# Last feed-forward part of a streaming encoder step: the down product by tokens, the final norm along rows

## What was changed

In the last feed-forward part the down product puts 128 tokens on the output partitions: the split activations (AH, AL, now scaled by 0.5) are the stationary side, the weights move in widths of 512, and three token tiles of 1024 features fill six banks of PSUM. Each bank starts with four transposes of X, so that the residual is in the sum. The weights come in 11 chunks of two whole rows of tiles. The last two chunks are multiplied for tiles 0 and 1 first, then for tile 2, half by half. The final norm sums squares along the rows on ScalarE, straight from PSUM, and scales with gains that are loaded as rows; each tile is stored as rows. The old end (sums on GpSimd and TensorE, spread product, scaling of eight tiles) is gone.

```diff
 N_NORMS = 3 * DEPTH + 1
-STORES = 2 + KD
+STORES = 2 + TT + 1
...
             Y = sb("Y", [P, KD, T], F32, r)
-            spread = sb("spread", [P, TT, P], F32, r)
+            ys = sb("ys", [P, 4, 4], F32, r)
+            offset_x2 = sb("offset_x2", [P, 48], F32, r)
             X2H = sb("X2H", [P, KD, T], F32R, r)
...
+        y_rows = Y[:, :, :].rearrange("p k n -> p (k n)").rearrange("p (t n) -> p t n", t=TT)
+        y_acc = ((down_ps[0], down_ps[1]), (norm_ps, misc_ps), (gate_ps[0], up_ps[0]))
+        y_squares = [x[:, :, :].rearrange("p e n -> p (e n)")[:, 0:HN] for x in (gs, si)]
...
                 self.first, self.last = c0 == 0, s + 1 == N_NORMS - 1
+                self.down_width = SLOT if self.last else HALF * P
+                self.a_scale = 0.5 if self.last else 1.0
...
+            def gain_rows(self):
+                return RAW[:, (self.c1 + N_DOWN - 2) % 2, 0:D_MODEL]
...
+                if self.last:
+                    for c in range(N_DOWN):
+                        load(sp, self.c1 + c, (self.c1 + c) % 2, [((0, D_MODEL), self.wd[:, 2 * c:2 * c + 1, :]),
+                                                                  ((D_MODEL, 2 * D_MODEL), self.wd[:, 2 * c + 1:2 * c + 2, :])])
+                    sp.wait_ge(lo_done, self.c1 + N_DOWN - 1)
+                    sp.dma_start(self.gain_rows(), a["g_rows"]).then_inc(sem("g_rows_in"), 16)
+                    return
                 with sp.Fori(0, KD) as m:
...
+                if self.last:
+                    self.pe_down_rows(pe)
+                    return
                 down_pair(0, True)
                 with pe.Fori(1, KD // 2) as i:
                     down_pair(i, False)
+            def pe_down_rows(self, pe):
+                def products(c, t, half, stop):
+                    s = (self.c1 + c) % 2
+                    ps = y_acc[t][half]
+                    for f in (0, 1):
+                        kk, at = 2 * c + f, f * D_MODEL + half * HN
+                        if t == 0 and half == 0:
+                            pe.wait_ge(self.al_done, self.n0 + kk + 1)
+                        ah, al = AH[:, kk, t * P:(t + 1) * P], AL[:, kk, t * P:(t + 1) * P]
+                        wh, wl = WH[:, s, at:at + HN], WL[:, s, at:at + HN]
+                        pe.matmul(ps[:, :], ah, wh, start=False, stop=False)
+                        pe.matmul(ps[:, :], ah, wl, start=False, stop=False)
+                        mm = pe.matmul(ps[:, :], al, wh, start=False, stop=(stop and f == 1))
+                    return mm
+                for t in range(TT):
+                    if t == TT - 1:
+                        pe.wait_ge(self.scaled, self.n0 + KF - 1)
+                        pe.wait_ge(self.act_done, self.n0 + KF - 1)
+                    for half, ps in enumerate(y_acc[t]):
+                        for k in range(HN // P):
+                            pe.matmul(ps[:, k * P:(k + 1) * P], X[:, half * (HN // P) + k, t * P:(t + 1) * P], ident[:, :],
+                                      start=(k == 0), stop=False, is_transpose=True)
+                for c in range(N_DOWN - 2):
+                    pe.wait_ge(lo_done, self.c1 + c + 1)
+                    for t in range(TT):
+                        for half in (0, 1):
+                            mm = products(c, t, half, False)
+                    mm.then_inc(multiplied, 1)
+                for c in (N_DOWN - 2, N_DOWN - 1):
+                    pe.wait_ge(lo_done, self.c1 + c + 1)
+                    for t in range(TT - 1):
+                        for half in (0, 1):
+                            mm = products(c, t, half, c == N_DOWN - 1)
+                        if c == N_DOWN - 1:
+                            mm.then_inc(sem("y_acc"), 1)
+                for half in (0, 1):
+                    products(N_DOWN - 2, TT - 1, half, False)
+                    products(N_DOWN - 1, TT - 1, half, True).then_inc(sem("y_acc"), 1)
...
-                        act.activation(tile(AH, n), au[:, j, :], ACT.Copy).then_inc(self.ah_done, 1)
+                        act.activation(tile(AH, n), au[:, j, :], ACT.Copy, scale=self.a_scale).then_inc(self.ah_done, 1)
...
                     act.wait_ge(sem("eps_set"), 1)
                     act.activation(root_y[:, 0:1], root_y[:, 3:4], ACT.Sqrt).then_inc(sem("y_rooted"), 1)
-                    with act.Fori(0, KD - 1) as m:
-                        split(m, 0, HALF * P)
-                        split(m, 1, HALF * P)
+                    for c in range(self.c1 + 2, self.c1 + N_DOWN):
+                        split_hi(act, c, c % 2, c // 2, SLOT)
                     return
...
-                        dve.tensor_tensor(tile(AL, n), au[:, j, :], tile(AH, n).bitcast(F32), ALU.subtract).then_inc(self.al_done, 1)
+                        if self.last:
+                            dve.scalar_tensor_tensor(tile(AL, n), au[:, j, :], self.a_scale, tile(AH, n).bitcast(F32),
+                                                     ALU.mult, ALU.subtract).then_inc(self.al_done, 1)
+                        else:
+                            dve.tensor_tensor(tile(AL, n), au[:, j, :], tile(AH, n).bitcast(F32), ALU.subtract).then_inc(self.al_done, 1)
...
-                gate_pair(KF // 2 - 1, (HALF * P, HALF * P))
+                gate_pair(KF // 2 - 1, (self.down_width, self.down_width))
+                if self.last:
+                    for c in range(self.c1 + 2, self.c1 + N_DOWN):
+                        split_lo(dve, c, c % 2, SLOT)
+                    return
...
-                norm_sums_pool(pool, self.s + 1, tiles=KD - 1 if self.last else KD)
-        def end_pe(pe):
-            sums = norm_ps[:, T:T + TT]
-            def keep_busy(n):
-                for _ in range(n):
-                    pe.matmul(gate_ps[0][:, 0:P], ones[:, :], ones[:, :], start=True, stop=True)
-            pe.wait_ge(sem("acc"), KD * N_NORMS - 1)
-            keep_busy(5)
-            pe.wait_ge(sem("sq_last"), 1)
+                if not self.last:
+                    norm_sums_pool(pool, self.s + 1)
+        def end_act(act):
             for t in range(TT):
-                pe.matmul(sums[:, t:t + 1], acc[:, t * P:(t + 1) * P], ones[:, 0:1], start=True, stop=False)
-                mm = pe.matmul(sums[:, t:t + 1], sq[:, 1, t * P:(t + 1) * P], ones[:, 0:1], start=False, stop=True)
-            mm.then_inc(sem("sum_done"), 1)
-            keep_busy(4)
+                for half in (0, 1):
+                    act.wait_ge(sem("y_acc"), t + 1 if t < TT - 1 else TT + half)
+                    act.activation(y_squares[half], y_acc[t][half][:, :], ACT.Square, accum_out=ys[:, half, t:t + 1]).then_inc(sem("y_sq"), 1)
+                act.wait_ge(sem("y_sq"), 2 * t + 2)
+                act.wait_ge(sem("y_bias"), t + 1)
+                act.activation(ys[:, 3, t:t + 1], ys[:, 1, t:t + 1], ACT.Sqrt, bias=ys[:, 2, t:t + 1], scale=1.0 / D_MODEL)\
+                    .then_inc(sem("y_root"), 1)
+            act.wait_ge(sem("y_gained"), 1)
+            act.wait_ge(sem("y_inverse"), TT)
+            act.activation(y_rows[:, TT - 1, 0:HN], y_rows[:, TT - 1, 0:HN], ACT.Copy, scale=ys[:, 3, TT - 1:TT]).then_inc(sem("y_scaled"), 1)
+            act.wait_ge(sem("y_scaled"), 1)
+            act.dma_start(out["y"][(TT - 1) * P:T, 0:HN], y_rows[:, TT - 1, 0:HN]).then_inc(sem("stored"), 16)
+        def end_dve(dve):
+            gain_rows = last_ffn.gain_rows()
+            dve.wait_ge(sem("g_rows_in"), 16)
             for t in range(TT):
-                pe.wait_ge(sem("y_spread"), t + 1)
-                mm = pe.matmul(misc_ps[:, t * P:(t + 1) * P], ones[:, :], spread[:, t, :], start=True, stop=True)
-            mm.then_inc(sem("y_root_in"), 1)
-        def end_act(act):
-            act.wait_ge(sem(f"x_ready{N_NORMS - 1}"), KD)
-            act.activation(sq[:, 1, :], X[:, KD - 1, :], ACT.Square).then_inc(sem("sq_last"), 1)
-            act.wait_ge(sem("sum_done"), N_NORMS)
-            act.wait_ge(sem("y_rooted"), 1)
-            act.activation(root_y[:, 0:TT], norm_ps[:, T:T + TT], ACT.Sqrt, bias=root_y[:, 3:4], scale=1.0 / D_MODEL)\
-               .then_inc(sem("y_rooted"), 1)
-        def end_dve(dve):
-            dve.wait_ge(sem("y_rooted"), 2)
-            dve.reciprocal(root_y[:, 0:TT], root_y[:, 0:TT]).then_inc(sem("y_inverse"), 1)
-            dve.wait_ge(sem("y_inverse"), 1)
-            for t in range(TT):
-                dve.tensor_scalar(spread[:, t, :], ident[:, :], root_y[:, t:t + 1], None, ALU.mult).then_inc(sem("y_spread"), 1)
-            dve.wait_ge(sem("y_root_in"), 1)
-            for m in range(KD):
-                dve.scalar_tensor_tensor(Y[:, m, :], X[:, m, :], gain(FINAL_GAIN + m), misc_ps[:, 0:T],
-                                         ALU.mult, ALU.mult).then_inc(sem("y_done"), 1)
+                dve.wait_ge(sem("y_sq"), 2 * t + 1)
```

(33 more changed lines are left out.)

## The computation

```python
def rmsnorm(x, g):
    xf = x.astype(jnp.float32)
    y = xf * lax.rsqrt(jnp.mean(xf * xf, axis=-1, keepdims=True) + EPS)
    return (y * g.astype(jnp.float32)).astype(x.dtype)

def swiglu(h, wg, wu, wd):
    return (jax.nn.silu(h @ wg) * (h @ wu)) @ wd

def ffn_half(x, g, wg, wu, wd):
    return x + 0.5 * swiglu(rmsnorm(x, g), wg, wu, wd)

def reference(...):
    xp, xs = x_prompt, x_sample
    for i in range(DEPTH):
        f1 = (norm_ffn1[i], w_ffn1_gate[i], w_ffn1_up[i], w_ffn1_down[i])
        xp = ffn_half(xp, *f1)
        xs = ffn_half(xs, *f1)
...
        xp = xp + mp
        xs = xs + ms
        f2 = (norm_ffn2[i], w_ffn2_gate[i], w_ffn2_up[i], w_ffn2_down[i])
        xp = ffn_half(xp, *f2)
        xs = ffn_half(xs, *f2)
    y_prompt = rmsnorm(xp, norm_final)
    y_sample = rmsnorm(xs, norm_final)
...
```

## Where the time went without the edit

| | |
|---|---|
| median of 3 runs | 1635.82 us |
| profiled execution: time, span | 1635.74 us, 1634.0 us |
| busy: PE, DVE, ACT, GpSimd | 1616.1, 818.5, 619.0, 263.3 us |
| chain that ended last, PE's share | 96% |
| DMA | 236.44 MB, mean 145 GB/s |
| one split of (mostly) 2048 columns: ACT, DVE | 1.692, 2.042 us |

### One profiled run, no edit

The page is one execution under the profiler, slowest core; times in us unless marked ns, Lnnn a source line. Parts: engine busy times, 40 slices in busy tenths (PEclk is TensorE's granted clock), DMA queues, the critical chain, the costliest instruction groups (busy, mean ns, idle before and its releaser), DMA issues.

```text
span 1634.0 us, 24798 instructions
## 1 busy us (share of the span) xinstructions
PE 1616.1 (99%) x9414; PEld 1562.7 (96%) x9414; DVE 818.5 (50%) x974; ACT 619.0 (38%) x773; POOL 263.3 (16%) x247
## 2 busy tenths in 40 slices
PE   9999999989999999999999999999999999999998
PEld 9999999968999999999999999898989899999998
DVE  6544344764364443445444344574747485444333
ACT  6333332464354442324444223324243354443321
POOL 0111022521121110221111032102020211111031
PEclk9999999999999999999999999999999999999999
DMA  7444344545244443444444345565565754444342
GB/s 203 123 128 128 111 127 131 168 151 179 60 113 125 128 128 107 130 137 134 122 121 124 106 127 191 185 223 210 204 228 186 246 180 130 122 124 126 106 125 91
DMA packets 344032, 236.44 MB, mean 145 GB/s; under 512 B 8432, under 2 KB 313264, under 8 KB 343856
## 3 DMA queue, kind: packets, MB, share of 16 engines
q1 hardware_dynamic: 343840, 235.75, 47.8%
q10 hardware_dynamic: 144, 0.04, 0.0%
HBM read 214.82 MB, written 20.94 MB: 144 GB/s over the span
## 4 chain that ended last, share of the span: by engine, by line
PE 96%; DVE 2%; ACT 1%; DMA 1%; SPq 0%; issue 0%; DVEq 0%; ACTq 0%
PE bank L158 27%; PE bank L159 27%; PE bank L160 27%; PE bank L1481 1%; PE bank L1480 1%; PE bank L1479 1%; PE bank L345 1%; PE bank L1546 1%; PE bank L1516 1%; PE bank L933 1%; PE bank L1587 1%; PE bank L903 1%; PE bank L907 1%; DMA kt<-kpeT_dram 0%; PE bank L1505 0%; DVE XL L170 0%
## 5 line engine op out<-in xcount | busy, mean ns | idle before, releaser
L128 ACT ACTIVATE WH<-RAW 128x2048 fp32r<-128x2048 f32 (+2 forms) x195 | 329.5, 1692 | 583.5 <-PE bank L160 549.4
L135 DVE TENSOR_TENSOR WL<-RAW,WH 128x2048 fp32r<-128x2048 f32 (+2 forms) x195 | 397.9, 2042 | 277.1 <-ACT WH L128 276.9
L158 PE MATMUL bank<-XH,WH 128*128 128x384 f32 x1376 | 462.9, 336 | 0.0
L160 PE MATMUL bank<-XH,WL 128*128 128x384 f32 x1376 | 459.8, 334 | 0.0
L159 PE MATMUL bank<-XL,WH 128*128 128x384 f32 x1376 | 459.7, 334 | 0.0
L158 PEld LDWEIGHTS bank<-XH,WH 128*128 128x128 f32 x1376 | 258.3, 188 | 4.1 <-issue 2.0
L159 PEld LDWEIGHTS bank<-XL,WH 128*128 128x128 f32 x1376 | 258.4, 188 | 1.0
L160 PEld LDWEIGHTS bank<-XH,WL 128*128 128x128 f32 x1376 | 258.3, 188 | 0.0
L160 PE MATMUL bank<-AH,WL 128*128 128x384 f32 x704 | 235.1, 334 | 0.0
L158 PE MATMUL bank<-AH,WH 128*128 128x384 f32 x704 | 235.1, 334 | 0.0
L159 PE MATMUL bank<-AL,WH 128*128 128x384 f32 x704 | 235.1, 334 | 0.0
(11 more groups left out here) (259 smaller groups left out, 1767.8 us busy)
## 6 DMA issues: line engine op xcount, KB each, us to landing
RAW<-w_ffn_gate_dram SPq DMA_DIRECT2D x86, 512.0 KB, 3.9
RAW<-w_ffn_up_dram SPq DMA_DIRECT2D x86, 512.0 KB, 5.1
RAW<-w_ffn_down_dram SPq DMA_DIRECT2D x64, 384.0 KB, 4.0
RAW<-w_ret_in_dram SPq DMA_DIRECT2D x48, 512.0 KB, 4.7
RAW<-w_ffn_down_dram SPq DMA_DIRECT2D x64, 320.0 KB, 3.3
st<-state_ret_dram SPq DMA_DIRECT2D x32, 512.0 KB, 7.1
new_state_sample_dram<-st SPq DMA_DIRECT2D x32, 512.0 KB, 6.6
RAW<-w_ret_out_dram SPq DMA_DIRECT2D x16, 512.0 KB, 4.0
```

Of the source, the lines that this page charges most:

```text
L128: ins = act.activation(dst(WH), src, ACT.Copy)
L135: ins = dve.tensor_tensor(dst(WL), src, dst(WH).bitcast(F32), ALU.subtract)
L158: pe.matmul(ps, wh, xh, start=first, stop=False)
L160: return pe.matmul(ps, wl, xh, start=False, stop=last)
```

## A guess before measuring

The prediction took the last feed-forward part to be bound by TensorE: a down stage 0.6 us longer and a tail 6.5 us shorter, net 5.9 us saved, give 1630.0 us, range 1628.2 to 1632.0.

## On the chip

Run time stayed within half a per cent, down by 0.34%.

The changed kernel takes 1630.31 us (median of 7 runs, 1630.03 to 1631.41) where the kernel before takes 1635.82 us (7 runs, 1635.22 to 1636.58): 5.5 us less, a ratio of 0.9966 with a 95% interval of 0.9955 to 0.9977. The span of the profiled execution falls from 1634.0 to 1628.8 us.

The account below looks back on a forecast made before the run.

Parts of the forecast that it names:

- the place where the time comes from: Tail after TensorE's last product: 4.6 to 5.0 us against 11.4, so 6.5 us saved, net 5.9.
- The down stage gets slightly longer: TensorE in the down stage: 2.6 us of new transposes against products 2.0 us cheaper, together 0.6 us longer.
- products that get 2.0 us cheaper: Down stage: 528 products of 384 columns, 91.8 us, become 396 of 512 columns, 89.8 us.
- Pricing a transpose: Start of the down product: six transposes take 0.66 us from first start to next group, so 24 take 2.6 us.
- The path behind the last product: After TensorE's last product: square, root, reciprocal, scaling, handovers and store, 4.6 to 5.0 us in all.
- the store too short: End of the kernel: the last store was taken at 2.5 us, as in the kernel before.
- The order of the last two chunks: End of the down stage: the last two chunks leave 5.4 us of other tokens' work before the final tile's sums.
- The strongest way to the other side: Down stage: longer load, split, product chain stalls TensorE about 1 us at ten chunk boundaries, about 1640 us; slower 0.03.
- The splits of 2048 columns: Wider chunks in the down stage: about 1.7 us on ScalarE, 2.0 on VectorE, within TensorE's 8.2 us; no stall.

## Afterwards

### Why the prediction was right, and where a term was off

**The main cause.** The time that fell is the time behind the last product of TensorE: 11.36 us before, 5.20 us after, in a total that fell by 5.5 us (1635.82 to 1630.31 us). It is short because the squares, roots and scalings of two token tiles, and the squares of half of the last one, run while TensorE still multiplies. With nothing changed but that all squares wait for the last product, the kernel took 1635.30 us and the stretch grew to 10.05 us: the gain was gone, although the column sums over partitions, the spread product and the eight scalings of the old end were still absent. So 4.85 of the 6.16 us are this overlap, and 1.31 us the rest, the dropped work less the longer store. The prediction named this as the place where the time comes from: it forecast 6.5 us saved here and 5.9 us in all, 1630.0 us; 6.16 us were saved here and 5.5 us in all.

**The down stage gets slightly longer: right in direction, 0.3 us short.** The forecast was 0.6 us more, from 24 transposes at 2.6 us and products that get 2.0 us cheaper. The transposes took 2.62 us; with them left out the kernel took 1628.02 us, and the stage was the 89.81 us of the products alone. The 396 products of 512 columns took 89.82 us against a forecast of 89.8. What was mis-sized is the stage in the kernel before: it was read as 91.8 us from a window that began 0.3 us early, while its 528 products of 384 columns took 91.53 us. The saving on products is therefore 1.71 us, and the stage grew by 0.91 us.

**Pricing a transpose.** One transpose's record lasts about 0.27 us, but the transposes start 0.109 us apart (2.62 us for 24). The prediction priced them by their starts, at 2.6 us. By the records the sum would have been 24 x 0.27 = 6.5 us, and the forecast gain 2.0 us instead of 5.9. The record of the transposes (duration min, median, max in ns):

```profile
L456 PE MATMUL bank<-ident,X x24: 270/272/273, 1531.0 to 1533.5; 128*128 128x128 f32 x24
```

The Trainium skill, page "TensorE: Matmul & The Clock Gate", section "Part 4: PE-mode transpose", states about 275 ns for a 128 x 128 transpose of bf16 in one kernel's context. This trace agrees for the record of one (272 ns, in float32), and shows that back to back the price is 0.109 us.

**The path behind the last product: computing right, the store too short.** The forecast was 4.6 to 5.0 us in all: 2.1 to 2.5 us of computing and 2.5 us of store, as long as in the kernel before. The computing, from the last product to the end of the last scalings, took 2.04 us. The store took 3.16 us, and this is the term that missed. The amount is not the reason. The two traces from the last scaling to the end, before and then after (each digit is the busy share of the DMA engines in one of 40 equal slices, in tenths):

```profile
DMA  9999998999999998999999984100000000000000
DMA packets 415, 0.56 MB, mean 223 GB/s; under 512 B 50, under 2 KB 415, under 8 KB 415
```

```profile
DMA  0000000000489999889999999997200000000000
DMA packets 288, 0.52 MB, mean 166 GB/s; under 512 B 32, under 2 KB 32, under 8 KB 288
```

Both kernels still have about half a megabyte to move, and both end about 0.9 us after the DMA engines fall idle. In the kernel before, these engines are busy with earlier tiles' stores from the first slice on; in the changed kernel they stand still for 10 of 40 slices, 0.8 us, until the first bytes of the last two stores move. The 2.5 us was read from a store in a stream of eight, where this start was hidden. The traces show this difference; no run here varied it.

The bytes count as well. With half of each of the two last stores left out, the time from the last scaling to the end fell to 2.53 us. So 256 KB cost 0.63 us, and an estimate for no bytes at all is 3.16 - 2 x 0.63 = 1.9 us. Four single executions with both stores whole took 3.12 to 3.17 us, so the difference is clear, but the ends of the spans are given to 0.1 us only, and both figures are rough. The Trainium skill, page "DMA: Bandwidth & Descriptors", section "Anatomy of one DMA — SWDGE (gpsimd) path", puts one DMA of another issue path at about 2.0 us fixed plus the bytes at 436 GB/s. The runs agree in size: 1.9 us, and 262,144 bytes in 0.63 us is 416 GB/s.

**The order of the last two chunks.** The prediction counted the products of the final tile (5.4 us) as the cover for the other tiles' norm, without saying how much cover is needed. With the last two chunks in the usual order, and so 2.7 us between tiles, the kernel took 1630.38 us, the same as with the new order (1630.31). The gain comes from finished tiles ahead of the end, and the plain order supplies them too: there the last scaling ended 2.08 us after the last product, against 2.04 us.

**The strongest way to the other side did not come.** The fear was that the longer chain of load, split and product would stall TensorE by about 1 us at each boundary between two chunks of weights, 1640 us in all. TensorE was busy for 89.80 of the 89.82 us of the products. The splits of 2048 columns did cost more than the 1.7 and 2.0 us that were assumed, 1.92 and 2.29 us, because the means in the profile of the kernel before mix wide and narrow chunks; the 8.2 us of products per chunk cover them.

### What to carry to other kernels

When one engine is busy to the end, look at the stretch behind its last instruction and choose an output layout in which finished parts can be normalised and stored while the engine still works on the rest; here that was worth 4.9 us, and the down stage, with its transposes, grew by 0.9 us. Price short matmuls and transposes by the distance of their starts, not by their records, and cut the windows at the first and last instruction of a stage. Price the last store by the bytes that remain after the last computation and by whether the DMA engines are already moving when it is issued: a store read from the middle of a stream hides the start, which was 0.8 us here.

### What was not expected

- A new order of the last two chunks had no measurable effect: with the plain order the kernel took 1630.38 us, with the new one 1630.31, although VectorE was on the path in the plain one.
- The last stores of the changed kernel took 0.65 us longer than those of the kernel before (3.16 against 2.51 us), although slightly less was left to move (0.52 against 0.56 MB).
- Executions of the same work differ before the changed part: the down stage began at 1530.00 us in one profiled execution and at 1531.16 us in another, so differences of one microsecond between single spans say nothing here, while the length of the stage repeats within 0.01 us (the products took 89.81 us in the one and 89.82 us in the other).
- A square with a sum over 512 columns on ScalarE is two instructions, 0.60 us and an accumulator read of 0.19 us, which together took 0.68 us.
